# Half of a depthwise convolution's channel tiles moved from TensorE to VectorE, two products moved to GpSimd, and new instruction orders, in a hybrid recurrence and attention layer

### What does this kernel compute?

```python
# per layer (DEPTH = 1); BATCH = 16, SEQ = 2048, D_MODEL = 1024, D_LRU = D_ATTN = 512
h = rms_norm(x, norm_g) * (1.0 + scale[:, None, :]) + shift[:, None, :]
z = h @ w_in
xl, gl, q, k, v, ga = jnp.split(z, cuts, axis=-1)

xl = causal_depthwise_conv(xl, conv_w, conv_b)          # 4 taps, each channel by itself
y_lru = rg_lru(xl, ...) * jax.nn.silu(gl)
#   in rg_lru:  a = exp(log_a);  mult = sqrt(-expm1(2.0 * log_a))      (1 - a*a under the root)
#               h[t] = a[t] * h[t-1] + mult[t] * (i * xl)[t]

q = rms_norm(q.reshape(B, S, N_HEADS, HEAD_DIM), q_norm_g)
k = rms_norm(k.reshape(B, S, N_HEADS, HEAD_DIM), k_norm_g)
y_att = moba_attention(q, k, v).reshape(B, S, D_ATTN) * jax.nn.silu(ga)
#   per query: own causal block of 256 keys and the top 3 past blocks by q . mean(k); softmax; @ v

y = jnp.concatenate([y_lru, y_att], axis=-1) @ w_out
return x + gate[:, None, :] * y
```

### Which lines change?

Channel tiles 0 and 1 (NCV = 2) no longer use the diagonal matmuls: ScalarE writes the last tap with the bias from PSUM, and VectorE adds the other three taps in place ("c2", "c1", "cv"). Tiles 2 and 3 stay on TensorE. The product with the attention gate leaves "fin" and becomes GpSimd's "fy", by way of a new buffer FO in two halves, where OT was shared with other steps before. The squared decay, before a second exponential on ScalarE, becomes a product of the decay with itself on GpSimd ("a2"). The orders of all five queues are new.

```diff
@@ -16,11 +16,12 @@
 NSEQ = 2
 NT = 8
 EPS = 1e-6
+NCV = 2
 NPE = 2
 NEG = -1.0e30
 
 C_IDENT, C_TRI, C_IND2, NCON = 0, 128, 256, 258
-P_CT, P_BADA, P_NORMG, P_CONVB, P_LBA, P_LBI, P_LAM, P_GQ, P_GK, NPAR = 0, 16, 32, 40, 44, 48, 52, 56, 57, 58
+P_CT, P_BADA, P_NORMG, P_CONVB, P_LBA, P_LBI, P_LAM, P_GQ, P_GK, P_CONVW, NPAR = 0, 16, 32, 40, 44, 48, 52, 56, 57, 58, 74
 
 
 def _consts():
@@ -78,38 +79,38 @@
 PE_ORDER = (
-    "bbadbbddcchchchihicihcidhicoiephoeifopjfplkjekegglchggrifbboorfojdbpokbdlcchcjprhkpooilcrphfifhdijoockdhpjiglcpp"
+    "bbabbdcchchihccihhichcidhidiodoieopfefelkgpgekclphrbbfrigjdgoobdobplfkcchcjrhkppolcirohhicopfpoodoidfpphikglcieo"
...
@@ -121,20 +122,22 @@
         return [(kind, n, i) for n, i in at]
     ada, gate = [("ada", 0, 0)], [("gate", 0, x) for x in range(4)]
     zqk = [("zk" if q >= 4 else "zq", n, q % 4) for n, q in q_]
+    cvp, cvd = [p for p in us if p[1] >= NCV], [p for p in us if p[1] < NCV]
     ss, bc = row("ss", q_), row("bc", q_)
     sel = [("sel", 0, B) for B in range(16) if B % 8 >= 4]
     mt = [("mt", 0, B) for B in range(16) if B % 8 >= 4]
     qk = [("qk", H, g) for H in range(64) for g in range(G0[H], G0[H + 1])]
     ou = [("ou", B, x) for B in range(16) for x in range(4)]
     tr = row("tr", us[:NPE * 4])
-    pe = [ada, tr, zqk, row("zv"), row("zg"), row("zx"), row("zl"), ss, bc, row("cv"), row("gr"), row("gi"), sel,
+    pe = [ada, tr, zqk, row("zv"), row("zg"), row("zx"), row("zl"), ss, bc, row("cv", cvp), row("gr"), row("gi"), sel,
           mt, qk, [("pv", H, g) for k, H, g in qk], ou, gate]
     act = [row("xl"), zqk, row("zv"), row("zg"), row("zx"), row("zl"), row("cv"), row("gr"), row("gi"), row("gx"),
            [("sq", n, p) for n in range(NT) for p in range(2)], mt, qk]
     dve = [ada, row("xl"), row("xn"), tr, [("mo", n, p) for n in range(NPE, NT) for p in range(2)], zqk, ss, bc, [("km", n, i) for n, i in q_ if i >= 4], row("zx"), row("zl"),
-           row("zg"), row("cv"), row("gi"), row("s1"), row("s2"), row("s3"), sel,
+           row("zg"), row("c2", cvd), row("c1", cvd), row("cv"), row("gi"), row("s1"), row("s2"), row("s3"), sel,
            [("fin", 0, H) for H in range(64)], ou, gate]
-    pool = [row("xl"), ss, row("rx", q_), [("tri", H, G0[H + 1] - 1) for H in range(64)], [("ones", 0, 0), ("ones", 0, 1)], [("wg", 0, 0), ("wo", 0, 0)]]
+    pool = [row("xl"), ss, row("rx", q_), [("tri", H, G0[H + 1] - 1) for H in range(64)], [("ones", 0, 0), ("ones", 0, 1)], [("wg", 0, 0), ("wo", 0, 0)],
+            [("fy", 0, H) for H in range(64)], row("a2")]
     sp = [row("xd", us[4:]), row("ht", us[NPE * 4:]), [("yd", 0, H) for H in range(64)], [("st", B, a) for B in range(16) for a in range(2)],
           [("rl", B, a) for B in range(16) for a in range(2)], [("gl", 0, x) for x in range(3)]]
     return pe, act, dve, pool, sp
...
@@ -197,6 +200,7 @@
     OT = sb("OT", [128, 512], F32)
+    FO = sb("FO", [128, 2, 256], F32)
...
@@ -341,6 +345,13 @@
     def h_before(n, i):
 
         return (n, i - 2) if i >= 2 else (n - 1, i + 2)
+
+    def xl_free(w, n, i):
+
+        if xl_before(n, i)[1] < NCV:
+            w.wait_ge(d_lru, ("t0",) + xl_before(n, i))
+        else:
+            w.wait_ge(p_w, wn("cv", *xl_before(n, i)))
 
     def yl_before(n, i):
         return ("yl",) + xl_before(n, i)
@@ -425,7 +436,7 @@
                 w.wait_ge(d_lru, ("head", n, i))
                 w.wait_ge(ld_dw, 0)
                 for jj in range(4):
-                    o = e.matmul(wb(st)[:, :], DW[:, i * 4 + jj, :], XL[:, i % 2, jj:jj + 512], start=(jj == 0), stop=(jj == 3))
+                    o = e.matmul(wb(st)[:, :], DW[:, (i - NCV) * 4 + jj, :], XL[:, i % 2, jj:jj + 512], start=(jj == 0), stop=(jj == 3))
                 o.then_inc(p_w.sem, p_w.tick(wnum[st]))
             elif k in ("gr", "gi"):
                 w.wait_ge(d_lru, ("xcb", n, i))
@@ -557,9 +568,17 @@
                 e.activation(TMP[:, tslot[st], :], wb(st)[:, :], AF.Tanh, scale=0.5).then_inc(a_w.sem, a_w.tick(m))
             elif k == "zx":
                 w.wait_ge(p_w, m)
-                w.wait_ge(p_w, wn("cv", *xl_before(n, i)))
+                xl_free(w, n, i)
                 w.wait_ge(d_lru, ("tail",) + xl_before(n, i))
-                e.activation(XL[:, i % 2, 3:515], wb(st)[:, :], AF.Copy).then_inc(a_w.sem, a_w.tick(m))
+                if i < NCV:
+                    e.activation(XL[:, i % 2, 3:515], wb(st)[:, :], AF.Copy).then_inc(a_lru.sem, a_lru.tick(("xl", n, i)))
+                else:
+                    e.activation(XL[:, i % 2, 3:515], wb(st)[:, :], AF.Copy).then_inc(a_w.sem, a_w.tick(m))
+            elif k == "cv" and i < NCV:
+                m = wnum["zx", n, i]
+                w.wait_ge(d_lru, yl_before(n, i))
+                e.activation(LS[i % 2]["XC"], W[m % 3][:, :], AF.Identity, bias=PAR[:, P_CONVB + i:P_CONVB + i + 1],
+                             scale=PAR[:, P_CONVW + i * 4 + 3:P_CONVW + i * 4 + 4]).then_inc(a_w.sem, a_w.tick(m))
             elif k == "cv":
                 w.wait_ge(p_w, m)
                 w.wait_ge(d_lru, yl_before(n, i))
@@ -580,11 +599,9 @@
                 w.wait_ge(a_w, wn("gr", n, i))
                 e.activation(L["AA"], L["MM"], AF.Exp, bias=sm(S_HC + i), scale=sm(S_HC + i)) \
                     .then_inc(a_lru.sem, a_lru.tick(("aa", n, i)))
-                w.wait_ge(a_lru, ("aa", n, i))
-                e.activation(L["MM"], L["MM"], AF.Exp, bias=sm(S_HC2 + i), scale=sm(S_HC2 + i)) \
-                    .then_inc(a_lru.sem, a_lru.tick(("a2", n, i)))
             elif k == "sq":
-                w.wait_ge(a_lru, ("a2", n, i * 2 + 1))
+                w.wait_ge(g_a2, (n, i * 2))
+                w.wait_ge(g_a2, (n, i * 2 + 1))
                 m0, m1 = LS[0]["MM"], LS[1]["MM"]
                 pair = bcast(m0, [[m1.offset - m0.offset, 2], [1, 512]])
                 e.activation(pair, pair, AF.Sqrt, bias=sm(S_ONE), scale=-1.0).then_inc(a_lru.sem, a_lru.tick(("sq", n, i)))
@@ -622,8 +639,7 @@
         w.wait_ge(a_par, "tc")
         e.scalar_tensor_tensor(SMB[:], sm(S_TC, S_TC + 16), 1.0, PAR[:, P_CT:P_CT + 16], ALU.add, ALU.mult) \
             .then_inc(d_par.sem, d_par.tick("scb"))
-        e.tensor_scalar(sm(S_HC, S_HC + 4), sm(S_SP, S_SP + 4), -4.0, None, ALU.mult)
-        e.tensor_scalar(sm(S_HC2, S_HC2 + 4), sm(S_SP, S_SP + 4), -8.0, None, ALU.mult).then_inc(d_par.sem, d_par.tick("hc"))
+        e.tensor_scalar(sm(S_HC, S_HC + 4), sm(S_SP, S_SP + 4), -4.0, None, ALU.mult).then_inc(d_par.sem, d_par.tick("hc"))
         w.wait_ge(ld_con, 0)
         e.tensor_copy(CB[:], CST).then_inc(d_con.sem, d_con.tick("cb"))
         for st in dve_plan:
@@ -723,17 +739,31 @@
             elif k == "zg":
                 w.wait_ge(a_w, m)
                 if n:
-                    w.wait_ge(d_y, n * 8 - 1 if i >= 2 else n * 8 - 5)
+                    w.wait_ge(g_y, n * 8 - 1 if i >= 2 else n * 8 - 5)
                 e.scalar_tensor_tensor(GA[:, i, :], TMP[:, tslot[st], :], 1.0, wb(st)[:, :], ALU.add, ALU.mult) \
                     .then_inc(d_w.sem, d_w.tick(m))
-            elif k == "cv":
-                w.wait_ge(a_w, wnum["zx", n, i])
+            elif k in ("c2", "c1", "cv"):
+                XC = LS[i % 2]["XC"]
                 w.wait_ge(d_lru, ("head", n, i))
-                e.tensor_copy(TL[:, i, 0:3], XL[:, i % 2, 512:515]).then_inc(d_lru.sem, d_lru.tick(("tail", n, i)))
-                w.wait_ge(a_w, m)
+                if i < NCV:
+                    t = {"c2": 2, "c1": 1, "cv": 0}[k]
+                    w.wait_ge(a_lru, ("xl", n, i))
+                    if t == 2:
+                        e.tensor_copy(TL[:, i, 0:3], XL[:, i % 2, 512:515]).then_inc(d_lru.sem, d_lru.tick(("tail", n, i)))
+                        w.wait_ge(a_w, wnum["zx", n, i])
+                    w.wait_ge(d_lru, ("t%d" % (t + 1), n, i))
+                    e.scalar_tensor_tensor(XC, XL[:, i % 2, t:t + 512], PAR[:, P_CONVW + i * 4 + t:P_CONVW + i * 4 + t + 1], XC,
+                                           ALU.mult, ALU.add).then_inc(d_lru.sem, d_lru.tick(("t%d" % t, n, i)))
+                    if t:
+                        continue
+                    w.wait_ge(d_lru, ("t0", n, i))
+                else:
+                    w.wait_ge(a_w, wnum["zx", n, i])
+                    e.tensor_copy(TL[:, i, 0:3], XL[:, i % 2, 512:515]).then_inc(d_lru.sem, d_lru.tick(("tail", n, i)))
+                    w.wait_ge(a_w, m)
                 for g in ("gr", "gi"):
                     w.wait_ge(p_w, wn(g, n, i - 1) if i else wn(g, n - 1, 3))
-                e.tensor_copy(XCB, LS[i % 2]["XC"]).then_inc(d_lru.sem, d_lru.tick(("xcb", n, i)))
+                e.tensor_copy(XCB, XC).then_inc(d_lru.sem, d_lru.tick(("xcb", n, i)))
             elif k == "gi":
                 L = LS[i % 2]
                 w.wait_ge(a_w, m)
@@ -815,19 +845,12 @@
                 rd = sm(S_RD + (H % 2) * 4, S_RD + (H % 2) * 4 + 4)
```

(75 more changed lines are left out.)

### What does the profiler show before the change?

How to read it: one execution, slowest core, us unless ns; L and a number is a source line. 1 busy time by engine, 2 the same in 40 slices (tenths; PEclk the granted TensorE clock), 3 DMA queues, 4 the chain that set the end, 5 groups by cost and what they waited for, 6 DMA issues and landing times.

```text
span 818.2 us, 20134 instructions; the slowest of 8 cores (815.3 to 818.2 us)
## 1 busy us (share of the span) xinstructions
PE 740.7 (91%) x6736; PEld 384.7 (47%) x6736; DVE 532.1 (65%) x1156; ACT 578.0 (71%) x765; POOL 272.4 (33%) x256
## 2 busy tenths in 40 slices
PE   0268899999999999999999999999999999999886
PEld 0223344444554555555554545444545555555442
DVE  1035688888777767766456888787778767655244
ACT  2103577778678788888998767667886788889870
POOL 7017224522741245211213645523641245111010
PEclk9999999999999999999999999999999999999999
DMA  8999984252154225332204326352253111122114
GB/s 167 181 198 163 169 135 114 46 152 49 32 162 111 80 58 111 101 80 74 85 2 107 99 78 141 83 151 83 56 137 66 63 38 52 39 82 63 55 56 136
DMA packets 68166, 78.80 MB, mean 96 GB/s; under 512 B 45921, under 2 KB 52193, under 8 KB 68066
## 3 DMA queue, kind: packets, MB, share of 16 engines
q1 hardware_dynamic: 58178, 62.05, 28.0%
q0 software_dynamic: 9888, 15.47, 12.7%
HBM read 65.70 MB, written 16.78 MB: 101 GB/s over the span
## 4 chain that ended last, share of the span: by engine, by line
PE 80%; DMA 5%; ACT 4%; issue 4%; DVE 4%; POOL 2%; DVEq 0%; ACTq 0%; POOLq 0%; SPq 0%
PE W L386 24%; PE W L517 13%; PE W L409 11%; PE OB L504 9%; PE S L477 8%; DMA KV<-w_ada 4%; PE S L483 4%; PE W L428 3%; ACT PT L607 2%; PE W L420 2%; PE W L433 2%; PE W L399 1%; POOL RSC L871 1%; PE W L439 1%; DVE HT L657 1%
## 5 line engine op out<-in xcount | busy, mean ns | idle before, releaser
L607 ACT ACTIVATE PT<-S 128x1024 bf16<-128x1024 f32 x224 | 222.7, 1023 | 31.6 <-PE S L483 20.0
L386 PE MATMUL W<-HT,WI 128*128 128x512 bf16 x1024 | 238.6, 379 | 2.3 <-DVE TMP L672 0.8
L883 POOL TENSOR_TENSOR PT<-PT,CB 128x512 bf16<-128x512 bf16 x64 | 77.9, 1217 | 311.5 <-ACT PT L603 304.2
L871 POOL TENSOR_TENSOR RSC<-SM 128x8 bf16<-128x8 f32 x64 | 113.6, 1776 | 118.8 <-DVE SM L677 118.8
L386 PEld LDWEIGHTS W<-HT,WI 128*128 128x128 bf16 x1024 | 93.9, 98 | 107.4 <-issue 9.2
L504 PEld LDWEIGHTS OB<-KV,PT 128*128 128x128 bf16 x2176 | 91.0, 97 | 60.8 <-issue 34.8
L504 PE MATMUL OB<-KV,PT 128*128 128x65 bf16 x2176 | 108.6, 194 | 8.7 <-ACT PT L607 4.4
L409 PE MATMUL W<-WI,HT 128*128 128x512 bf16 x480 | 113.4, 379 | 0.9 <-DVE SM L677 0.6
L477 PE MATMUL S<-QR,KV 64*128 64x256 bf16 (+1 forms) x1152 | 101.5, 266 | 3.5 <-ACT PT L607 3.2
L517 PE MATMUL W<-WO,YL 128*128 128x512 bf16 x256 | 66.6, 383 | 3.6 <-DMA YA<-Y 2.3
L409 PEld LDWEIGHTS W<-WI,HT 128*128 128x128 bf16 x480 | 43.7, 97 | 49.8 <-issue 4.5
(11 more groups left out here) (111 smaller groups left out, 974.1 us busy)
## 6 DMA issues: line engine op xcount, KB each, us to landing
X<-x SPq DMA_DIRECT2D x63, 512.0 KB, 4.3
out<-X SPq DMA_DIRECT2D x32, 512.0 KB, 3.0
WI<-w_in POOLq DMA_DIRECT2D x5, 1024.0 KB, 61.1
KV<-w_ada POOLq DMA_DIRECT2D x8, 512.0 KB, 25.8
KV<-w_ada POOLq DMA_DIRECT2D x2, 1024.0 KB, 59.3
WO<-w_out POOLq DMA_DIRECT2D x1, 2048.0 KB, 73.4
WI<-w_in POOLq DMA_DIRECT2D x8, 128.0 KB, 37.5
YA<-Y SPq DMA_TRANSPOSE x64, 3.1
```

The source lines that it names most:

```text
L386: o = e.matmul(wb(st)[:, :], WI[:, kt, ft * 128:(ft + 1) * 128], HT[:, n % 2, kt, :], start=(kt == 0), stop=(kt == 7))
L607: e.activation(PT[:, g % 2, :], S[g % 2][:, :], AF.Exp).then_inc(a_ex.sem, a_ex.tick(g))
L871: e.tensor_tensor(RSC[:, c:c + 8], sm(S_SSQS + c, S_SSQS + c + 8), bcast(sm(S_NHALF), [[0, 8]]), ALU.pow).then_inc(g_rsc.sem, g_rsc.tick(( ...
L883: e.tensor_tensor(p, p, bcast(TRI, [[0, 2], [0, 2], [1, 128]]), ALU.mult).then_inc(g_tri.sem, g_tri.tick(H))
```

### How fast was the old version?

| | before |
|---|---|
| time, median of 3 runs | 820.76 us (820.39 to 870.28) |
| the profiled execution's own time, and its span | 819.73 us, 818.2 us |
| spans of the 8 cores | 815.3 to 818.2 us |
| busy: TensorE, VectorE, ScalarE, GpSimd | 740.7, 532.1, 578.0, 272.4 us |
| TensorE idle in the first 80 us; from 80 to 780 us; in the last 38 us | 46.8, 21.0, 9.5 us |
| granted TensorE clock, mean of each core | 0.994 to 0.998 |

### Faster or slower?

The kernel now needs 0.9% less time.

| | before | after |
|---|---|---|
| times | 820.39, 820.76, 821.31, 870.28 us | 812.87, 814.2, 885.15, 925.47 us |
| ratio to before, 95% interval | | 0.991, 0.9886 to 0.9934 |
| profiled execution's own time, and its span | 819.73 us, 818.2 us | 814.2 us, 812.6 us |
| spans of the 8 cores | 815.3 to 818.2 us | 804.5 to 812.6 us |

The changed kernel takes about 813.5 us, 7 us less than before: a gain of 0.9%, within 2%.

What follows compares the result with a forecast made beforehand. The prediction took TensorE to bound the kernel, busy 740.7 of 818.2 us. 820.8 less 16.4 us of convolution gave 804.4; with a little back for new waits it predicted 805 us, range 793 to 820.

Steps and rivals of the forecast that it cites:

- What leaves TensorE: On TensorE: half of the convolution leaves, 64 of 128 matmuls, with all 128 taking 32.9 us of busy time; worth 16.4 us.
- What it is worth at the end: Whole kernel: 820.8 us less the convolution's 16.4 us gives 804.4 us, with a little given back, so 805 us.
- a little: Allowance for new waits, added to the sum of 804.4 us to reach the predicted 805 us.
- no sure gain: Start of the kernel, where TensorE idles 46.8 us in the first 80: the rewritten orders move it, no gain counted.
- That the other engines hide the new work: VectorE stays near 538 us, GpSimd rises from 272 to some 350 us; longer waits should mostly hide behind attention's matmuls.
- The rival in which GpSimd's products cost twice the estimate: GpSimd's float32 products slow VectorE, mask and normalisation arrive late through 64 head pairs, near 840 us; slower by over 2%: 0.10.
- That TensorE's time comes off the end one for one: End of the kernel: the 16.4 us of convolution removed from TensorE are subtracted in full from 820.8 us.
- ScalarE's 22 us less: On ScalarE: 32 of the 64 exponentials leave, about 26 us.

### Why was the prediction too hopeful?

**What leaves TensorE: right.** The forecast put half of the convolution at 16.4 us of TensorE's time, and it went from 32.9 to 16.5 us.

**What it is worth at the end: the step that failed.** The forecast was 820.8 less 16.4, with "a little" given back for new waits: 0.6 us, for 805 us. The kernel took 813.5 us. About 9 us were given back. In the two profiles, on the slowest cores, it is 10.8 us: 6.7 us as longer busy time of the matmuls that stayed (TensorE's busy time fell by 9.7 us, from 740.7 to 731.0, where 16.4 us of work had left; the 1024 projection matmuls alone grew from 238.6 to 246.2 us) and 4.1 us as more idle time (77.5 to 81.6), which leaves 5.6 us of span, from 818.2 to 812.6. The slowest core after the change is the one with the longest early wait.

**The main cause of the missing gain is that the new orders let TensorE wait for loads, mostly early.** With three such places mended, the kernel took 807 us instead of 813.5. The forecast named the start, and saw there "no sure gain"; it priced no loss. Three orders cost it:

- TensorE takes the first tile of the keys' projection after one tile of the values', not three. It then stands idle for 6.6 to 10.4 us, until that part of w_in has landed, and does half or more of the next 16 matmuls at half clock (5.4 to 6.5 us by core, against 3.6). At 62.5 us it is 16 matmuls behind the old kernel. With two tiles of the values put back in front, the wait on the slowest core fell from 10.4 to 3.0 us and the kernel took 810.9 us.
- GpSimd issues the load of w_out at 108.9 us, not at 44.6. A load of x beside it took 9.4 us (median 4.6), ScalarE stood 3.1 us before it, and TensorE 2.5 us behind ScalarE. With the load of w_out alone put back early, loads of x there took 3.4 to 6.0 us, that wait was gone and the kernel took about 811.5 us.
- ScalarE's order has two steps that square newly loaded x for the norm, near 128 and 418 us, ahead of steps whose results TensorE waits for. With the first two repairs TensorE's wait near 128 us was already gone and the kernel took 808.7 us (ratio 0.9862, 0.9834 to 0.989); with these squares put later as well, the wait of up to 2.2 us near 418 us went too, and it took 807 us (0.9833, 0.9809 to 0.9857), against 0.991 (0.9886 to 0.9934) for the change as made.

Together that is 6.5 of the 9 us, and the gain is then 13.7 us of the 16.4. Only the three together stand clear of the noise by their times; what each does by itself rests on the waits in the traces.

**That the other engines hide the new work: right, as far as tried.** VectorE's 48 multiply-adds took 850 ns each, not the 756 forecast, GpSimd's 64 gate products 783 ns instead of some 610, and its 32 squares of the decay 1092 ns instead of 1217; busy times came to 547 and 358 us against forecasts of 538 and 350. With the multiply-adds cut to one column VectorE lost 27 us and the kernel 1.5 us, within the noise. GpSimd's products were not cut by themselves. The rival in which GpSimd's products cost twice the estimate, slow VectorE, and the kernel ends near 840 us did not come: from 440 to 760 us, with more work on both, TensorE idles 3.9 us less than before. The Trainium skill, "SBUF — State Buffer", section "Who interferes with whom", says that a VectorE instruction with two inputs in SBUF contends with a GpSimd instruction that reads SBUF. The trace agrees as far as it goes: the multiply-adds, which are of that kind, take 748 ns in the median, and the longest, 1687 ns at 253 us, ran beside a mask product and a gate product of GpSimd. No run shows that this reaches the end.

**That TensorE's time comes off the end one for one: not so by itself.** In the kernel before, with 48 convolution matmuls left out and nothing else touched, TensorE shed 10.4 us and the kernel only about 4.5 us (815.9 us): the rest turned into small waits of TensorE. That the fixed orders of the other engines make these waits is argued, not shown. So matmuls left out are not enough for the gain; with the three repairs the whole change gets 13.7 us. How much of this comes from the new orders, and how much from ScalarE's 22 us less (578.0 to 555.8; the forecast had 26), was not separated. Where the last 2.7 us of the 16.4 went stays open.

### What carries over to other kernels?

On a bottleneck engine that is 97% busy in its middle, count the matmul time that is removed as an upper bound, and look for the loss where that engine idles: at the start, where a new order decides which load it waits for first. When an order is rewritten, compare the issue time of every large load with the old one, and see what waits for a small load beside it. An engine that works in order passes its wait on: a step that waits for a load belongs behind the steps that the bottleneck engine needs.

### What did the hardware show?

A wait of TensorE can cost more than its length. With 10.4 us of idling up to 56 us, the granted clock of the stretch from 50 to 60 us was 0.50, 1.2 GHz, and the 16 matmuls behind the wait took 6.47 us; with the wait cut to 1.9 us by the three repairs, 3.61 us at 2.4 GHz. A wait of 2.5 us at 128 us was followed by eight matmuls in 3.22 us, which take 1.89 us elsewhere in the same stretch. On a second core they took 2.46 us, and on the other six, after waits of 1.0 to 2.6 us, 1.89 us: a wait of this length does not always bring the lower clock. The Trainium skill, "TensorE: Matmul & The Clock Gate", section "What's actually happening", puts it so: "the default state is throttled, and activity releases the throttle"; the trace agrees, with these numbers. So a stall can be dearer than the idle column of the profile says.

A load of x, 512 KB, took 9.4 us from issue to landing while 2 MB of w_out streamed in, against 4.6 us in the median. Over all cores the two loads of x there took 7.9 to 11.7 us, and 3.4 to 6.0 us in the kernel that loads w_out early.
